# Compressed-page products of a decoder step: two matmuls with the same weights joined into one of 512 columns

### What does this kernel compute?

```python
def compress_rows(rows, w1, b1, w2):
    ...
    units = rows[:, :n_units * CMP_STRIDE].reshape(bsz, n_units, CMP_STRIDE, N_KV_HEADS, HEAD_DIM)
    w1p = w1.reshape(CMP_PARTS, CMP_STRIDE, HEAD_DIM, CMP_HIDDEN)
    h = b1
    for j in range(CMP_PARTS):
        h = h + jnp.einsum('bnsgd,sdh->bngh', units[:, j:j + n_cmp], w1p[j])
    return jax.nn.gelu(h) @ w2
```

### What does the change do?

Head by head and rest by head use the same weights. They become one matmul of 512 columns whose moving operand reads two places of one buffer (the rests, then, a fixed distance on, the heads) and which fills a whole PSUM bank: the first half collects the rests' products, the second half those of the heads; head by rest still has 256 columns and is added to the second half. An item has 64 matmuls in place of 96, over the same number of columns. At the end the halves are joined: ACT copies the first half to SBUF, DVE adds it into the second, then ACT applies Gelu. These three come in the item after, the Gelu between the second portion of heads and the sines. The sample products now go to the bank of the second products, ahead of the input product, and ACT takes them first.

```diff
+        both, heads = PSUM[:, mm_bank(k), :], PSUM[:, mm_bank(k), 2 * P:4 * P]
         for t in range(8 * part, 8 * part + 8):
             w = slice(t % 8 * P, (t % 8 + 1) * P)
-            nc.tensor.matmul(o, WH[:, part, w], hi, start=t == 0, stop=False)
-            nc.tensor.matmul(o, WH[:, part, w], lo, start=False, stop=False)
-            last = nc.tensor.matmul(o, WL[:, part, w], hi, start=False, stop=t == TAPS - 1)
+            nc.tensor.matmul(both, WH[:, part, w], rests_and_heads(k, t), start=t == 0, stop=t == TAPS - 1, skip_group_check=True)
+            last = nc.tensor.matmul(heads, WL[:, part, w], ROWS_H[k % 2][:, t % 16, :, t // 16:t // 16 + P], start=False, stop=False,
+                                    skip_group_check=True)
...
+    def rests_and_heads(k, t):
+        at = 2 * NROW * (t % 16) + t // 16
+        both = PAGE_ROWS[k % 2][:, at:]
+        return bass.AP(both.tensor, both.offset, [both.ap[0], [HEAD_FROM_REST[k % 2], 2], [NROW, 2], [1, P]])
...
+    def rest_half_act(act, k):
         act.wait_ge(cmp_part, 4 * k + 4)
...
+        nc.scalar.activation(GEL[:, :], PSUM[:, mm_bank(k), 0:2 * P], ACT.Copy).then_inc(cmp_halves, 1)
...
+    def gelu_act(act, k):
+        act.wait_ge(cmp_halves, 2 * k + 2)
+        nc.scalar.activation(GEL[:, :], PSUM[:, mm_bank(k), 2 * P:4 * P], ACT.Gelu_apprx_tanh,
...
+    def join_halves_dve(dve, k):
+        head = PSUM[:, mm_bank(k), 2 * P:4 * P]
+        dve.wait_ge(cmp_halves, 2 * k + 1)
+        nc.vector.tensor_tensor(head, head, GEL[:, :], ALU.add).then_inc(cmp_halves, 1)
...
             heads_act(act, k + 1, 0, 2)
+            rest_half_act(act, k - 1)
...
             heads_act(act, k + 1, 2, 4)
+            if not final:
+                gelu_act(act, k - 1)
...
-            gelu_act(act, k)
             if p >= 2 and p % 2 == 0:
                 gelu_y_act(act, p // 2 - 1)
...
             rests_dve(dve, k + 1, 0, 2)
+            join_halves_dve(dve, k - 1)
```

More of the change, by code:

```diff
@@ L160, in trunk_kernel @@
     NROW = P + 2
-    ROWS_H[0] = sb("rows_head0", [P, TAPS // 2, 2, NROW], F32R)
+    ROW_SIZE = TAPS // 2 * 2 * NROW
+    HEAD_FROM_REST = [(sb.at - xl_at) // 4, ROW_SIZE]
+    sb.at += 4 * ROW_SIZE
     rl_at = sb.at
[L163 to L166, removed]
+    rh1_at = rl_at + 4 * ROW_SIZE
+    sb.at += 8 * ROW_SIZE
+    PAGE_ROWS = [sb(f"rows{k}", [P, HEAD_FROM_REST[k] + ROW_SIZE], F32R, at=at) for k, at in enumerate((xl_at, rl_at))]
+    rows_at = lambda k, at: PAGE_ROWS[k][:, at:at + ROW_SIZE].rearrange("p (t g n) -> p t g n", g=2, n=NROW)
+    ROWS_L = [rows_at(k, 0) for k in range(2)]
+    ROWS_H = [rows_at(k, HEAD_FROM_REST[k]) for k in range(2)]
     w2k_at = sb.at
@@ L360, in trunk_kernel @@
     bc_loaded, bc_ready, bct_tp, bct_done = (sem(n) for n in ("bc_loaded", "bc_ready", "bct_tp", "bct_done"))
-    cmp_tp, cmp_head, cmp_rest, cmp_part, cmp_gelu, cmp_mm2, cmp_out, cmp_kept, rope_part = (
-        sem(n) for n in ("cmp_tp", "cmp_head", "cmp_rest", "cmp_part", "cmp_gelu", "cmp_mm2", "cmp_out", "cmp_kept", "rope_part"))
+    cmp_tp, cmp_head, cmp_rest, cmp_part, cmp_halves, cmp_gelu, cmp_mm2, cmp_out, cmp_kept, rope_part = (
+        sem(n) for n in ("cmp_tp", "cmp_head", "cmp_rest", "cmp_part", "cmp_halves", "cmp_gelu", "cmp_mm2", "cmp_out", "cmp_kept", "rope_part"))
     pool_t1, dve_ks, pool_fs, act_abs, act_tab = (sem(n) for n in ("pool_t1", "dve_ks", "pool_fs", "act_abs", "act_tab"))
-    hn_chunk, hn_spread, pe_bu, pe_xs, act_x, pool_rot, dve_n, dve_g, dve_scan, pool_der, dve_n2, dve_h, pool_hs, pe_y, pool_fin = (
-        sem(n) for n in ("hn_chunk", "hn_spread", "pe_bu", "pe_xs", "act_x", "pool_rot", "dve_n", "dve_g", "dve_scan", "pool_der", "dve_n2", "dve_h", "pool_hs", "pe_y", "pool_fin"))
+    hn_chunk, pe_bu, pe_xs, act_x, pool_rot, dve_n, dve_g, dve_scan, pool_der, dve_n2, dve_h, pool_hs, pe_y, pool_fin = (
+        sem(n) for n in ("hn_chunk", "pe_bu", "pe_xs", "act_x", "pool_rot", "dve_n", "dve_g", "dve_scan", "pool_der", "dve_n2", "dve_h", "pool_hs", "pe_y", "pool_fin"))
     shift_stored = sem("shift_stored")
@@ L928, in trunk_kernel, with x_taken, samples_taken @@
     SPREAD = 4 * TS
-    def samples_at(c):
-        return mm_bank(2 * c + LEAD), slice(2 * P, 2 * P + 2 * SPREAD)
+    def x_taken(p):
+        return p + p // 2 + 2
+    def samples_taken(c):
+        return 3 * c + 1
     def mm_bank(k):
@@ L937, in second_at @@
     def second_at(k):
-        return (7, 2 * P) if k == NITEM - 1 else (SECOND_BANK, 0)
+        return (7, 0) if k == NITEM - 1 else (SECOND_BANK, 0)
     def item(k):
@@ L1033, in taps_pe @@
                 pe.wait_ge(cmp_gelu, k - 1)
-            if k - LEAD >= 0:
-                pe.wait_ge(act_x, k - LEAD + 1)
         if k % (2 * NKV) == 0:
             pe.wait_ge(rest_done, RING * (k // (2 * NKV)) + part + 1)
-        o = PSUM[:, mm_bank(k), 0:2 * P]
+        both, heads = PSUM[:, mm_bank(k), :], PSUM[:, mm_bank(k), 2 * P:4 * P]
         for t in range(8 * part, 8 * part + 8):
             w = slice(t % 8 * P, (t % 8 + 1) * P)
-            sh = t // 16
-            hi, lo = (r[k % 2][:, t % 16, :, sh:sh + P] for r in (ROWS_H, ROWS_L))
-            nc.tensor.matmul(o, WH[:, part, w], hi, start=t == 0, stop=False)
-            nc.tensor.matmul(o, WH[:, part, w], lo, start=False, stop=False)
-            last = nc.tensor.matmul(o, WL[:, part, w], hi, start=False, stop=t == TAPS - 1)
+            nc.tensor.matmul(both, WH[:, part, w], rests_and_heads(k, t), start=t == 0, stop=t == TAPS - 1, skip_group_check=True)
+            last = nc.tensor.matmul(heads, WL[:, part, w], ROWS_H[k % 2][:, t % 16, :, t // 16:t // 16 + P], start=False, stop=False,
+                                    skip_group_check=True)
         last.then_inc(cmp_part, 1)
+    def rests_and_heads(k, t):
+        at = 2 * NROW * (t % 16) + t // 16
+        both = PAGE_ROWS[k % 2][:, at:]
+        return bass.AP(both.tensor, both.offset, [both.ap[0], [HEAD_FROM_REST[k % 2], 2], [NROW, 2], [1, P]])
     def second_pe(pe, k):
@@ L1060, in second_pe @@
                 pe.wait_ge(bct_done, turned)
+                pe.wait_ge(act_x, samples_taken(turned - 1))
         if item(k)[0] == 0:
@@ L1091, in inputs_pe @@
             pe.wait_ge(bct_done, c + 1)
-            pe.wait_ge(hn_chunk, c + 1)
+            pe.wait_ge(hn_chunk, 2 * c + 2)
+            samples_pe(pe, c)
         if p >= 1:
-            pe.wait_ge(act_x, p)
-        if p - 1 + LEAD >= 1:
-            pe.wait_ge(cmp_gelu, p - 1 + LEAD)
+            pe.wait_ge(act_x, x_taken(p - 1))
         for h in range(2):
@@ L1101, in inputs_pe @@
         last.then_inc(pe_bu, 1)
-        if p % 2 == 0:
-            samples_pe(pe, c)
     def samples_pe(pe, c):
-        pe.wait_ge(hn_spread, c + 1)
-        bank, at = samples_at(c)
         for h in range(2):
-            o = PSUM[:, bank, at.start + SPREAD * h:at.start + SPREAD * (h + 1)]
+            o = PSUM[:, SECOND_BANK, SPREAD * h:SPREAD * (h + 1)]
             last = nc.tensor.matmul(o, BCT[:, c % 2, h, :], HSP[:, :, :].rearrange("p j n -> p (j n)"), start=True, stop=True)
@@ L1181, in take_x_act @@
             return
+        if p % 2 == 0:
+            take_samples_act(act, p // 2)
         act.wait_ge(pe_bu, p + 1)
@@ L1185, in take_x_act, with take_samples_act @@
             act.wait_ge(pool_fin, p - 1)
[L1186 to L1193, removed]
+        nc.scalar.activation(XRI[:, p % 2, :, :, 0:TP], PSUM[:, BU_BANK:BU_BANK + 2, :].rearrange("p t (h n) -> p t h n", h=2), ACT.Copy).then_inc(act_x, 1)
+    def take_samples_act(act, c):
+        act.wait_ge(pe_xs, c + 1)
+        if c >= 1:
+            act.wait_ge(pool_hs, 2 * c)
+        nc.scalar.activation(BUS[:, :, :, :].rearrange("p h j n -> p (h j n)"), PSUM[:, SECOND_BANK, 0:2 * SPREAD], ACT.Copy).then_inc(act_x, 1)
     def tables_act(act, p):
@@ L1203, in tables_act @@
         nc.scalar.activation(cs, cs, ACT.Sin, scale=TWOPI_IN, bias=EPSB[:, 1:2]).then_inc(act_tab, 1)
-    def gelu_act(act, k):
+    def rest_half_act(act, k):
         if not 0 <= k < NITEM:
@@ L1212, in gelu_act @@
             act.wait_ge(tp_evac, 4)
-        nc.scalar.activation(GEL[:, :], PSUM[:, mm_bank(k), 0:2 * P], ACT.Gelu_apprx_tanh,
+        nc.scalar.activation(GEL[:, :], PSUM[:, mm_bank(k), 0:2 * P], ACT.Copy).then_inc(cmp_halves, 1)
+    def gelu_act(act, k):
+        if not 0 <= k < NITEM:
+            return
+        act.wait_ge(cmp_halves, 2 * k + 2)
+        nc.scalar.activation(GEL[:, :], PSUM[:, mm_bank(k), 2 * P:4 * P], ACT.Gelu_apprx_tanh,
                              bias=GW[:, 48 + item(k)[0]:49 + item(k)[0]]).then_inc(cmp_gelu, 1)
@@ L1277, in stage1_act @@
             heads_act(act, k + 1, 0, 2)
+            rest_half_act(act, k - 1)
             keep_act(act, k - 2)
+            if final:
+                gelu_act(act, k - 1)
             if final:
@@ L1320, in stage1_act @@
                 first_units_act(act, 3)
-            gelu_act(act, k)
             if p >= 2 and p % 2 == 0:
```

(11 more changed lines are left out.)

### What does the profiler show before the change?

How to read it: one execution, slowest core, us unless ns; L and a number is a source line. 1 busy time by engine, 2 the same in 40 slices (tenths; PEclk the granted TensorE clock), 3 DMA queues, 4 the chain that set the end, 5 groups by cost and what they waited for, 6 DMA issues and landing times.

```text
span 3290.4 us, 69222 instructions
## 1 busy us (share of the span) xinstructions
PE 3208.3 (98%) x27708; PEld 3058.3 (93%) x27708; DVE 1952.1 (59%) x2281; ACT 1554.2 (47%) x1927; POOL 540.0 (16%) x477
## 2 busy tenths in 40 slices
PE   7999899999999999999999999999999999999998
PEld 6899899989999999999999997865999999999998
DVE  6787777765655544555665546455665554455566
ACT  4555555644544444444554433344554444444454
POOL 5666566610000000000000006000000000000000
PEclk9999999999999999999999999989999999999999
DMA  6444544456556555655556659889565655665553
GB/s 178 145 147 153 162 151 146 146 164 180 173 179 182 181 186 179 184 171 193 175 177 193 185 186 300 285 271 296 179 190 173 191 180 184 177 186 181 183 173 132
DMA packets 384392, 608.42 MB, mean 185 GB/s; under 512 B 52537, under 2 KB 144986, under 8 KB 383882
## 3 DMA queue, kind: packets, MB, share of 16 engines
q1 hardware_dynamic: 360954, 555.84, 54.2%
q10 hardware_dynamic: 20176, 44.08, 4.0%
q0 software_dynamic: 3024, 5.22, 0.4%
HBM read 594.83 MB, written 26.94 MB: 189 GB/s over the span
## 4 chain that ended last, share of the span: by engine, by line
PE 74%; POOL 11%; DVE 6%; issue 6%; ACT 2%; SPq 1%; DMA 1%; POOLq 0%; DVEq 0%; ACTq 0%
PE psum L406 22%; PE psum L407 22%; PE psum L408 22%; POOL prod_pool L1561 3%; POOL prod_pool L1575 3%; PE psum L2324 2%; PE psum L2334 1%; DVE turned L1403 1%; PE psum L2372 1%; POOL sines L1510 1%; PE psum L2222 1%; PE psum L2196 1%; POOL c_pad L1539 1%; POOL sines L1518 1%; DVE w_rest L389 1%
## 5 line engine op out<-in xcount | busy, mean ns | idle before, releaser
L389 DVE TENSOR_TENSOR w_rest<-w_raw,w_head 128x1024 fp32r<-128x1024 f32 x776 | 972.9, 1266 | 950.3 <-ACT w_head L385 949.6
L385 ACT ACTIVATE w_head<-w_raw 128x1024 fp32r<-128x1024 f32 x776 | 907.3, 1182 | 943.0 <-PE psum L408 910.4
L406 PE MATMUL psum<-act_head,w_head 128*128 128x264 f32 x4224 | 1204.1, 285 | 7.3 <-DVE act_rest L2755 6.1
L407 PE MATMUL psum<-act_rest,w_head 128*128 128x264 f32 x4224 | 1201.2, 284 | 0.0
L408 PE MATMUL psum<-act_head,w_rest 128*128 128x264 f32 x4224 | 1201.0, 284 | 0.0
L406 PEld LDWEIGHTS psum<-act_head,w_head 128*128 128x128 f32 x4224 | 824.2, 195 | 8.2 <-issue 6.3
L407 PEld LDWEIGHTS psum<-act_rest,w_head 128*128 128x128 f32 x4224 | 824.7, 195 | 0.2
L408 PEld LDWEIGHTS psum<-act_head,w_rest 128*128 128x128 f32 x4224 | 824.5, 195 | 0.0
L406 PE MATMUL psum<-hid_head,w_head 128*128 128x264 f32 x1408 | 400.0, 284 | 0.0
L407 PE MATMUL psum<-hid_rest,w_head 128*128 128x264 f32 x1408 | 399.9, 284 | 0.0
L408 PE MATMUL psum<-hid_head,w_rest 128*128 128x264 f32 x1408 | 399.8, 284 | 0.0
(11 more groups left out here) (421 smaller groups left out, 4037.1 us busy)
## 6 DMA issues: line engine op xcount, KB each, us to landing
w_raw<-in_ffn_w_gate SPq DMA_DIRECT2D x176, 512.0 KB, 4.3
w_raw<-in_ffn_w_up SPq DMA_DIRECT2D x176, 512.0 KB, 4.4
w_raw<-in_ffn_w_down SPq DMA_DIRECT2D x176, 512.0 KB, 3.7
w_raw<-in_cache_cmp_k SPq DMA_DIRECT2D x256, 128.0 KB, 2.6
w_raw<-in_cache_cmp_v SPq DMA_DIRECT2D x256, 128.0 KB, 2.7
w_raw<-in_ssm_w_glu SPq DMA_DIRECT2D x64, 512.0 KB, 4.3
w_raw<-in_ple_w_gate SPq DMA_DIRECT2D x64, 512.0 KB, 4.3
tiles<-in_cache_slc_v SPq DMA_DIRECT2D x128, 256.0 KB
```

Of the source, the lines that this page charges most:

```text
L385: nc.scalar.activation(pairs(WH, u), tiles_of(RAW, u), ACT.Copy).then_inc(head_done, 1)
L389: nc.vector.tensor_tensor(pairs(WL, u), tiles_of(RAW, u), pairs(WH, u).bitcast(F32), ALU.subtract).then_inc(rest_done, 1)
L406: nc.tensor.matmul(o, wh, head, start=k == 0, stop=False)
L407: nc.tensor.matmul(o, wh, rest, start=False, stop=False)
```

### How long did it take before?

| | before |
|---|---|
| median of 3 runs | 3290.86 us (3289.17 to 3291.69) |
| the profiled execution: its time, its span | 3292.27 us, 3290.4 us |
| busy share of the span: PE, DVE, ACT, POOL | 98%, 59%, 47%, 16% |
| 232.7 to 270.9 us (two items of stage 1): PE, DVE, ACT, POOL busy | 38.00, 30.58, 21.21, 24.36 of 38.20 us |
| PE clock granted in that stretch | 1.00 of full speed |
| idle of PE before the page matmuls L1043, all 1024 | 2.2 us |

### Faster or slower?

Change in run time: +0.59%.

The changed kernel takes 3308.80 us (median of 4 runs, 3305.03 to 3312.83) against 3290.02 us beside it (4 runs, 3286.33 to 3291.69): 18.8 us longer, ratio 1.0059, 95% interval 1.0041 to 1.0076. The forecast was 3282 us, with a range to 3297.

The account below looks back on a forecast made before the run. PE was taken to bound stage 1. From 3290.9 us, 24 us spared on page matmuls and 15 us given back by waits made 3282 us, range 3270 to 3297; faster 0.55, within 0.2% 0.31, slower 0.14.

Parts of the forecast that it names:

- 24 us spared on TensorE: Stage 1 page matmuls: a tap falls from 0.363 to 0.334 or 0.348 us, sparing 15 to 30 us over 32 items.
- 15 us given back by waits: PE waits after the Gelu delays the third portion of heads, in 16 items: 12 to 17 us back.
- More columns cost no more, so something per matmul or per weight load sets the pace, and it hides behind a longer matmul.: Page matmuls: 0.121 us each, 0.120 for 264 columns; streaming 512 columns estimated at 0.213 us, sparing 15 to 30 us.
- It is busy for 38.00 of 38.20 us in two items, and its records follow each other without a wait.: PE in stage 1: it is the bound, so what it is spared shows in the end unless a new wait arises.
- PE waits 0.6 to 0.9 us, and DVE's later rests may add 0.2 us, in 16 items.: Transposes needing the third portion's second rest: 1.36 us slack against 1.75 us delay and PE 0.24 to 0.48 us earlier.
- The added copy and add lie on engines with room.: The copy and add that join the halves, about 0.4 us each, were given no cost in the sum.
- The strongest way to a slower end is that a matmul of 512 columns costs the same as two of 256, so nothing is spared and the waits remain: 3300 us.: Page matmuls: 512 columns would take 0.242 us, ending at 3300 us; a slower end was given 0.14.

### Why was the prediction wrong?

The forecast was 24 us spared on TensorE, 15 us given back by waits, 3282 us in all. Measured were 3308.8 us, 18.8 more than before. Of the 27 us between forecast and measurement some 18 belong to the sparing (0.0054 us for each of 1024 taps is 5.5 us, not 24) and the other 9 or so to waits that were longer than forecast (18.8 + 5.5 is 24 us, not 15).

**The main cause** of the longer time is the place of Gelu on ScalarE. The change put it, with its table load in every second item (1.28 + 0.47 us), ahead of the sines and so ahead of the third portion of heads. That held VectorE back. The rounding of the next sines came behind everything that had piled up there, so GpSimd, which needs it, began 0.8 us later than before on the state-space pair. Its product, VectorE's joins, scans and second portion of rests followed late, and TensorE's transposes in the next item, which need these rests, stood for 1.73 us in every two items, where they had stood for 0.76. With Gelu alone moved behind the third portion the kernel took 3295.4 us against 3291.7 for the kernel before: 15 of the 19 us were gone. The second cause is VectorE's add of the halves, 0.42 us between the first rests and the scans; it lengthened the same chain by its own length and also held up the transposes of the third portion in the other item by some 0.3 us (0.39 us late with it, 0.06 with Gelu and the add moved). With it also moved behind the second portion of rests, the kernel took 3290.9 against 3291.0 us.

**"More columns cost no more, so something per matmul or per weight load sets the pace, and it hides behind a longer matmul."** This step failed, and with it the 15 to 30 us of gain. A matmul of 512 columns takes 0.24 us, as long as two of 256, and a tap (one matmul of 512 columns and one of 256, before three of 256) 0.357 us where 0.334 to 0.348 were forecast and 0.363 had been. Two spacings, 0.121 us for 256 columns and 0.120 for 264, had been read as one cost per matmul. But 3% of length can't tell a cost per matmul from one per column, and the two streams differed in more than their length: the 256 columns lie in two runs and the 264 in one. With neighbouring columns in every matmul, 512 took 0.235 us and 256 took 0.119 in the mean: the pace goes by columns, 0.45 ns each, and breaks between runs add about 0.6 ns each. By that pace 264 columns should take 0.123 us and took 0.121; why is open. Splitting the long matmul again cost 1.6 us with Gelu moved, and 3.2 us with Gelu and the add moved, each within overlapping ranges.

The Trainium skill, page "TensorE: Matmul & The Clock Gate", section "Back-to-back issue gap", gives N / 2.4 + 2.5 ns as the gap of an isolated matmul of N columns, 216 ns for 512, and about 131 ns a matmul as the spacing in a sustained stream of weight loads and matmuls with N = 512. The trace has such a stream, with 0.24 us for the matmul of 512 columns, and the trace decides. That a matmul's gap grows with its columns, as the page has it, the runs agree with.

**"It is busy for 38.00 of 38.20 us in two items, and its records follow each other without a wait."** Only nearly true, and this near miss hid the second limit. It was said of the kernel before. Between two portions of transposes it lost 0.76 us in every second item of the second half (0.61 showing as idle) and 0.35 in the first. So a chain through the input product, GpSimd, VectorE's joins, scans and rests ran level with TensorE already. What TensorE is spared inside it is lost, and what is added to it is paid in full.

**"PE waits 0.6 to 0.9 us, and DVE's later rests may add 0.2 us, in 16 items."** This was the wait at the first transposes that need a rest of the delayed portion, because Gelu delays the heads. The mechanism was right, the size and the place were not. The delay was followed to these transposes only, where TensorE lost 0.1 us, as the add had held it up one portion before (without the add it lost some 0.4 us there). Most of the delay was paid one item later (1.73 us, 0.76 before). All in all the waits of two items grew by 1.89 us, not by 0.8 to 1.1.

**"The added copy and add lie on engines with room."** Wrong for the add. VectorE was busy 80% of the time, but the add stood on a stretch without slack: leaving it out, with Gelu where the change put it, shortened two items by 0.38 us and the kernel from 18.8 to 13.0 us over the one before.

**"The strongest way to a slower end is that a matmul of 512 columns costs the same as two of 256, so nothing is spared and the waits remain: 3300 us."** This is what happened, nearly; 9 us are missing from it, the handed-on delay and the add.

### What carries over to other kernels?

Before a sum is built on "this engine is the limit", lay the starts of the same instruction in successive rounds side by side: a round that is 0.4 to 0.8 us longer than its neighbours shows a second chain that is level with the first, even where the busy share reads 99%. When an instruction is put earlier in an engine's list, follow the delay through every engine until it is either absorbed or comes back around the loop, and not only to the first one that waits. A cost per instruction and a cost per column are told apart by rows whose lengths differ by a factor, and whose operands are laid out alike. They are read as means over many rounds: two parts of one trace differed by 0.013 us a tap, five times as much as the means of the two kernels compared.

### What did the runs show of the hardware that was not expected?

In fp32r, at a granted clock of 1.00 (2.4 GHz, where a column per cycle would be 0.417 ns), the matmuls run at 0.46 ns a column in the mean, for 264 columns (0.121 us) as for 512 in one run (0.235 us). Breaks in the moving operand hardly matter: with four breaks fewer the mean tap took 0.354 us and not 0.357, some 0.6 ns a break. Why a column takes more than a cycle was not tried.

POOL's subtraction of 128 x 512 elements (L1544) took 2.21 us in the even items of the changed kernel and 1.27 in others. It started at 488.65 us, while VectorE's product of two SBUF operands ran from 488.49 for 1.22 us. In the kernel before the change POOL started first, and VectorE's product took 2.12 us beside it:

```profile
474.42 2.12 DVE L1386 TENSOR_TENSOR turned<-state_ri,sines 128x1024 f32<-128x1024 f32 x1 [0.31 <-ACT state_ri L1186]
```

```profile
474.18 1.27 POOL L1518 TENSOR_TENSOR sines<-sines 128x512 f32<-128x512 f32 x1 [2.20 <-DVE sines L1371]
475.42 3.37 POOL L1561 TENSOR_TENSOR prod_pool<-state_ri,sines 128x1024 f32<-128x1024 f32 x1
```

Who started first kept its time and the other paid. The Trainium skill, page "SBUF — State Buffer", section "Who interferes with whom", says that a VectorE instruction with two SBUF inputs contends with a GpSimd instruction that reads SBUF, and that the order of issue decides who waits; the trace agrees. It is no part of the loss: in the kernel before, the meeting fell on POOL's product instead, which took 3.37 us and not 2.38, so POOL's two instructions together took 4.61 us before (474.18 to 478.79) and 4.55 in the changed kernel (488.65 to 493.20).
